# An order written by hand and an order worked out by a list scheduler: a hybrid mLSTM and convolution layer on eight cores

### What does this kernel compute?

```python
mod = jax.nn.silu(c) @ w_ada + b_ada
sh1, sc1, gt1, sh2, sc2, gt2 = jnp.split(mod[:, None, :], 6, axis=-1)
h = rmsnorm(x, g_norm_mix) * (1.0 + sc1) + sh1
proj = h @ w_in + b_in
xin, bg, cg, q, k, v, o, ig, fg, gate_c, gate_m = jnp.split(proj, ...)
y_conv = bg * causal_dwconv(cg * xin, conv_mix_w)          # width 3
hm = mlstm_chunkwise(q, k, v, ig, fg)                      # 4 heads, chunks of 128, state 128 x 256
hm = jax.nn.sigmoid(o) * rmsnorm(hm, mlstm_head_g)         # norm by head
z = jax.nn.sigmoid(gate_c) * (y_conv @ w_proj_conv) + jax.nn.sigmoid(gate_m) * (hm @ w_proj_mlstm)
x = x + gt1 * (z @ w_out)
h = rmsnorm(x, g_norm_ffn) * (1.0 + sc2) + sh2
a, gt = jnp.split(h @ w_up, 2, axis=-1)                    # 2816 each
x = x + gt2 * ((jax.nn.silu(causal_dwconv(a, conv_ffn_w)) * gt) @ w_down)
return rmsnorm(x, g_final)
```

### What does the change do?

The program is written as a graph and ordered afterwards. `Graph.op` and `Graph.dma` record a task with its reads and writes; `weigh` gives each a duration; `plan` is a list scheduler that picks, again and again, the task that can start first, on each engine by the program's order where several are ready (with 60 added for a change of ScalarE's table), and gives it a bank, a weight slot or a row buffer out of a `Pool`; `emit` then writes the instructions engine by engine with the waits. The orders are fixed at build time. The core of the new class:

```diff
+def weigh(e, said):
+
+    name, a, k = said
+    if name == "matmul":
+        n = free_elems(k["rhs"])
+        f = 4 if k["rhs"].dtype == F32 else 1
+        return max(n * f / 2400.0 + 0.0025, 0.026)
+    if name == "dma_start":
+        out = k["out"]
+        elems = out.shape[0] * free_elems(out)
+        return elems * 4 / 330e3
...
+    HOP = 0.13
+    DRAIN = 0.17
+    LAND = 2.0
+    MARGIN = 0.0
+    FIXED = ()
...
+                    swap = e == "act" and t.table is not None and t.table != table
+                    key = (at if at > now[e] + 0.02 else now[e], t.prio + (60 if swap else 0))
+                    if mine is None or key < mine[0]:
+                        mine = (key, at, t, spot, swap)
+                if mine is not None and (pick is None or mine[1] < pick[1]):
+                    pick = mine
...
+            if t.q is not None:
+                go = now[e] + 0.4
+                o = "pool" if e == "sp" else "sp"
+                share = min(max(line[o] - max(line[e], go), 0.0), t.bytes)
+                line[e] = max(line[e], go) + t.bytes + share
+                if share > 0.0:
+                    line[o] += share
+                t.end = line[e] + self.LAND
+            else:
+                t.end = now[e] + (self.DRAIN if e == "pe" else 0.0)
...
+            for fn, pre, _ in t.ins:
+                need = {}
+                for p, raw in pre.items():
+                    if p.e == e == "pe":
+                        continue
```

In the program's text itself the step loop, the copy of the mLSTM's outputs, the up projection's start and the prefix state change (each bank now gathers one block of features over all chunks, and the k projections come ahead of it):

```diff
             at_K(0)
+            at_A(0)
             for i in range(nsteps):
...
-                if i < nch:
-                    at_A(i)
-                    if i + 1 < nch:
-                        at_K(i + 1)
-                fillers(q1)
+                if i + 1 < nch:
+                    at_K(i + 1)
+                fillers(s0 + (s1 - s0) // 3)
                 if i < nch:
                     at_B(i)
-                fillers(q2)
+                if i + 1 < nch:
+                    at_A(i + 1)
+                fillers(s0 + 2 * (s1 - s0) // 3)
                 if i < nch:
                     at_C(i)
...
-                xb = next_run4()
...
-                S.op("act", lambda e: e.activation(out=Xs[0][0:p], in_=psum[0:p, xb:xb + 4, 0:257], func=AF.Copy),
-                     reads=r_bank[xb:xb + 4], writes=[r_Xs[0]])
...
+                    S.op("act", lambda e, h=h, xb=xb: e.activation(out=Xs[0][0:p, h, :], in_=psum[0:p, xb.i, 0:257], func=AF.Copy),
...
-                if j == 0:
-                    up_a(0, si_a, head)
-                    up_a(1, si_a, head)
-                    pend()
-                    pend = None
-                    up_a(0, si_a, tail)
-                    up_a(1, si_a, tail)
-                    continue
...
+                up_a(j, gsl[j // 4][0])
+                if j:
+                    up_g(j - 1, gsl[(j - 1) // 4][1])
```

More of the change, by code:

```diff
@@ L31, with __init__ @@
 class Res:
-    __slots__ = ("name", "w", "r")
-    def __init__(self, name):
+    __slots__ = ("name", "w", "r", "item")
+    def __init__(self, name, item=None):
         self.name = name
         self.w = None
-        self.r = {}
+        self.r = []
+        self.item = item
 def RL(name, n):
     return [Res(f"{name}{i}") for i in range(n)]
[L44 to L73, removed]
@@ new lines, with __init__ @@
+class Task:
+    __slots__ = ("id", "e", "ins", "pre", "allocs", "cost", "prio", "left", "kids", "start", "end", "count", "sem", "table", "q", "bytes", "done")
+    def __init__(self, tid, e, prio):
+        self.id = tid
+        self.e = e
+        self.ins = []
+        self.pre = {}
+        self.allocs = []
+        self.cost = 0.0
+        self.prio = prio
+        self.kids = []
+        self.start = None
+        self.table = None
+        self.q = None
+        self.count = 0
+        self.sem = None
@@ new lines, with __init__, op @@
+class Graph:
+    HOP = 0.13
[3 more added lines that the diff above has]
+    FIXED = ()
+    def __init__(self):
+        self.tasks = []
+        self.open = {}
+        self.bias = 0.0
+        self.reuses = {}
+    def op(self, e, fn, reads=(), writes=(), inc=True, after=()):
+        t = self.open.get(e)
+        if t is None:
+            t = Task(len(self.tasks), e, len(self.tasks) + self.bias)
+            self.tasks.append(t)
+        shape = Shape()
+        fn(shape)
+        c = weigh(e, shape.said)
+        if shape.said[0] == "activation":
+            t.table = TABLE.get(shape.said[2]["func"])
+        pre = {}
@@ L131, in reuse, with edge, dma @@
+        return t
+    def edge(self, t, p, raw, pre):
+        if p is not t:
+            pre[p] = pre.get(p, False) or raw
+    def dma(self, q, out, in_, reads=(), writes=(), after=(), **kw):
+        t = self.op(q, lambda e: e.dma_start(out=out(), in_=in_, **kw) if callable(out) else e.dma_start(out=out, in_=in_, **kw), reads, writes, after=after)
+        t.q = q
+        t.bytes = t.cost
+        t.cost = 0.7 if q == "pool" else 0.25
+        return t
     def reuse(self, news, olds):
@@ L506, in gate_front @@
                  reads=[rg, r_raw], writes=[rg])
[L507 to L508 removed]
+            b0, b1 = banks.new(), banks.new()
             lf = gmt["logf"][:, 0:ng]
[L510 to L512 removed]
@@ L531, in _build @@
+            S.op("act", lambda e: e.activation(out=gmr["arow"][:, 0:ng], in_=psum[0:1, b3.i, 0:ng], func=AF.Copy), reads=[b3.res], writes=[rg])
         r_wGp = Res("wGp")
@@ L726, in run_stage @@
+        def run_stage(st, r_h, hooks, after, ahead=None):
             chunks, tbs, groups = LAY[st]
```

1179 lines of the change are left out of this document (599 added, 580 removed).

### What did one profiled run look like?

The page is one execution under the profiler, slowest core; times in us unless marked ns, Lnnn a source line. Parts: engine busy times, 40 slices in busy tenths (PEclk is TensorE's granted clock), DMA queues, the critical chain, the costliest instruction groups (busy, mean ns, idle before and its releaser), DMA issues.

```text
span 1521.8 us, 21505 instructions; the slowest of 8 cores (1505.6 to 1521.8 us)
## 1 busy us (share of the span) xinstructions
PE 1302.5 (86%) x7662; PEld 701.2 (46%) x7662; DVE 702.8 (46%) x1355; ACT 561.7 (37%) x1039; POOL 67.9 (4%) x103
## 2 busy tenths in 40 slices
PE   0778996677799887799997999697899987999998
PEld 0444544454466543466654444343444433444433
DVE  1573342455543234556664424355642354555524
ACT  2562316634422113454433241654422134545202
POOL 1000000000001010000000000000000000000000
PEclk9989998988999998899999999899999998999999
DMA  9874123104077876343353584113145173433502
GB/s 179 229 175 83 14 43 57 28 4 80 8 118 114 143 118 165 85 84 56 56 111 90 146 168 82 28 28 58 28 82 91 33 168 70 83 56 56 98 0 111
DMA packets 35128, 130.38 MB, mean 86 GB/s; under 512 B 2764, under 2 KB 3020, under 8 KB 35024
## 3 DMA queue, kind: packets, MB, share of 16 engines
q0 software_dynamic: 24944, 93.74, 36.1%
q1 hardware_dynamic: 10080, 35.27, 6.7%
HBM read 214.34 MB, written 8.39 MB: 146 GB/s over the span
## 4 chain that ended last, share of the span: by engine, by line
PE 71%; ACT 10%; DVE 7%; DMA 7%; issue 4%; DVEq 0%; POOL 0%; ACTq 0%; POOLq 0%; SPq 0%
PE psum L483 46%; PE psum L1152 11%; PE psum L765 4%; DMA wslot<-w_in 3%; PE psum L1232 2%; ACT sqj L849 2%; PE psum L663 2%; PE psum L1048 2%; DMA wslot<-w_ada 1%; DVE arena L926 1%; ACT sqj L432 1%; ACT xnb L856 1%; PE psum L466 1%; DMA xt<-xin 1%; DMA wslot<-w_out 1%
## 5 line engine op out<-in xcount | busy, mean ns | idle before, releaser
L483 PE MATMUL psum<-arena,wslot 128*128 128x512 bf16 (+1 forms) x4640 | 844.6, 344 | 57.2 <-ACT arena L904 29.7
L483 PEld LDWEIGHTS psum<-arena,wslot 128*128 128x128 bf16 x4640 | 457.2, 99 | 431.0 <-issue 86.7
L1152 PE MATMUL psum<-wslot,arena 128*128 128x512 bf16 x704 | 161.9, 394 | 14.0 <-DVE wslot L1143 14.0
L1092 DVE SCALAR_TENSOR_TENSOR arena<-arena,pcol_t 128x1028 f32<-128x1028 f32 (+3 forms) x96 | 114.9, 1197 | 56.7 <-ACT arena L1089 51.7
L1152 PEld LDWEIGHTS psum<-wslot,arena 128*128 128x128 bf16 x704 | 70.7, 101 | 104.3 <-issue 27.7
L432 ACT ACTIVATE sqj<-arena 128x1024 bf16<-128x1024 f32 (+1 forms) x49 | 51.6, 1054 | 176.3 <-DVE arena L1155 111.2
L989 ACT ACTIVATE arena<-psum,pcol_t 128x512 bf16<-128x512 f32 (+1 forms) x80 | 47.9, 603 | 176.9 <-PE psum L483 175.8
L1094 ACT ACTIVATE arena<-arena 128x1028 f32<-128x1028 f32 (+3 forms) x48 | 47.4, 987 | 125.8 <-DVE arena L1092 125.7
L1048 PE MATMUL psum<-wslot,arena 128*128 128x512 bf16 (+1 forms) x272 | 65.2, 403 | 11.2 <-DVE wslot L1024 11.2
L997 DVE TENSOR_TENSOR arena<-psum,arena 128x512 bf16<-128x512 f32 (+1 forms) x40 | 23.3, 582 | 83.4 <-PE psum L483 83.4
L1079 ACT ACTIVATE arena<-psum 128x512 f32<-128x512 f32 (+1 forms) x110 | 52.3, 512 | 24.9 <-DVE arena L1076 12.8
(11 more groups left out here) (176 smaller groups left out, 1108.7 us busy)
## 6 DMA issues: line engine op xcount, KB each, us to landing
wslot<-w_in POOLq DMA_DIRECT2D x32, 1024.0 KB, 10.7
xt<-xin SPq DMA_DIRECT2D x31, 512.0 KB, 5.3
wslot<-w_ada POOLq DMA_DIRECT2D x12, 1024.0 KB, 15.0
wslot<-w_up_a POOLq DMA_DIRECT2D x10, 1024.0 KB, 9.6
wslot<-w_up_g POOLq DMA_DIRECT2D x10, 1024.0 KB, 12.8
arena<-xin SPq DMA_DIRECT2D x16, 512.0 KB, 18.1
wslot<-w_down POOLq DMA_DIRECT2D x8, 1024.0 KB, 9.2
y<-arena SPq DMA_DIRECT2D x16, 512.0 KB, 2.7
```

The lines of the kernel that those rows point to most:

```text
L483: S.op("pe", lambda e: e.matmul(psum[:, b, 0:n], lhsT=wv[:, k, wcol0:wcol0 + 128], rhs=src[:, k, t0:t0 + n], start=(k == 0), stop=(k == 7) ...
L1092: S.op("dve", lambda e: e.scalar_tensor_tensor(out=t3[:, e0:e1], in0=a_s[:, s_ + e0:s_ + e1], scalar=pcol[:, cw + s_:cw + s_ + 1], in1=t3[ ...
L1152: S.op("pe", lambda e: e.matmul(psum[:, b, :], lhsT=act_t[jj][:, t0:t0 + 128], rhs=wv[:, jj % 8, :], start=(jj == 0), stop=(jj == NFF - 1) ...
```

### How fast was the old version?

| | |
|---|---|
| median of 3 runs | 1528.11 us (1527.98 to 1528.61) |
| span of the profiled execution, slowest core (core 2) | 1521.8 us |
| spans of the eight cores | 1505.6 to 1521.8 us |
| TensorE, VectorE, ScalarE busy | 1302.5, 702.8, 561.7 us |
| granted TensorE clock, mean of the span | 0.941 of 2.4 GHz |

### What was expected?

Bound by order, not capacity: TensorE idles up to 219 us and then runs at a lower clock. Gains 45 + 28 + 17 + 10 + 8 + 5 + 8 = 121 off 1521.8 leave 1400.8, plus 6.3: 1407 us, range 1350 to 1465.

### Did it help?

The kernel now needs 11.4% less time.

The changed kernel takes 1353.47 us (median of 4 runs, 1352.28 to 1355.28) against 1528.05; the ratio is 0.886 (95% interval 0.8846 to 0.8874). Forecast were 1407, with a range of 1350 to 1465.

A forecast was written before the change was run, and what follows sets the result against it.

The forecast's parts named there:

- the prediction's first step: mLSTM, stage 0: scores follow the previous step's state update, so scaled state and masked scores are ready three projections ahead.
- The step at 15 us: mLSTM steps, both stages: 15 us each, ends 13.0 and 17.5, old 20.5; gains 45 in stage 0, 28 in stage 1.
- Rival 2: TensorE is filled: mLSTM steps of 13.3, out-projections at three quarters of their gap, front at 14; 1363 us, chance 0.20.
- The price of the waits on the own engine: mLSTM step: about 0.1 us gap per dependent pair, 0.16 against overlapping operations; eight pairs per engine give 1.3 a step.
- The rest: Merge and first up projection: taken as matmul-bound, gain 0 us (-4 and 4).
- half its gap: First output projection: 33.7 us in reach from idle and clock, half taken, 17 (8 and 26), as DMA is 0.80 busy.
- The front: Before the mLSTM steps: K weights up to 8 us later, k projections covering the gate chain; net gain 8 (-8 and 16).
- Rival 3: mLSTM conv steps: the clock stays down at 0.88, a step near 16.8, 27 us less gain; 1434 us, chance 0.08.
- Rival 1: mLSTM steps bound by the chain from Xs evacuation to normalised rows: 17.5 a step, 37 less gain, 1444 us; chance 0.14.
- Rival 4: Front loses: K weights 8 us late and nothing won back, 16 off the sum, 1423 us; chance 0.08.
- Rival 5: Weight tiles: planned landing 5.5 us too early holds up engine orders; slower if over 22 tiles late, 1535 or more; chance 0.05.
- the reserve of 2 us for chains: mLSTM step: allowance above the 13.0 us of TensorE work, for three engines near 13 and a frozen order, giving 15.

### Why the prediction held, and where it was off

The direction and the main mechanism were right: without the planned order the other edits gain nothing on the whole. Program order on every engine with all other edits kept is slower than before. Of those edits only the early scores were taken out under the scheduler, and that made no difference; by hand they are worth 1%. So the prediction's first step, that the scores win by standing three projections ahead, isn't needed for the gain: one projection ahead does as well once the other engines are ordered. What the copy by head, the finer waits, the free banks and the new prefix state add under the scheduler wasn't tried. The forecast was 53 us short of the gain, 48.6 of it in the span's terms (121 for 169.6), the other 5 in the 6.3 us that it added as time outside the span; that time is 1.2 to 1.4, and the rest was a quick profiled execution. Term by term, forecast and measured between the marks:

| | forecast | measured |
|---|---|---|
| front, to the first outputs | 8 | 9.0 |
| mLSTM steps, stage 0 | 45 | 57.4 |
| mLSTM steps, stage 1 | 28 | 38.5 |
| first output projection, up projection | 17 | 3.3 |
| second output projection, up projection | 10 | 15.3 |
| down 0 with the next q, k and v | 8 | 16.8 |
| down 1 to the end | 5 | 7.6 |
| the rest: last step to output projection, twice | 0 | 14.7 and 6.9 |

- **The step at 15 us was the largest error of size.** The terms behind it were right: 13.0 for TensorE (12.9 measured), less for the others (VectorE 11.2 busy, ScalarE 9.5). What I added to it, 2 us for a chain and a frozen order, isn't there. TensorE bounds the step (51.70 of 52.63), and the 15 steps are 1.5 shorter than forecast, 23 us. Rival 2, with steps of 13.3, was the nearest, and its 1363 came nearer to the result than the sum. That is in part luck: its steps came true, but the output projections, for which it had some 39 us, won 18.6, and its front 9 instead of 14; the 21.6 below, which it put at nothing, stand in their place.
- **The price of the waits on the own engine was near, and it costs next to nothing here.** Four masked scores took 1.12 us together before; three now take 1.25 with the same 0.34 each. That is a pitch of 0.26 from start to start (0.78 over three) against 0.45 (0.91 over two), so 0.19 each, and I had 0.16. The rule that the Trainium skill gives for copies, in "VectorE: DVE Perf Modes", section "The DRAIN you can't avoid", that a semaphore after each costs nothing extra, doesn't hold for these operations; the measurement decides. But TensorE is busy for 51.70 of the 52.63 us of four conv steps, so all waits on VectorE together cost those steps 0.93 us at most.

  The old scores, in the kernel before:

```profile
323.25 1.12 DVE L816 SCALAR_TENSOR_TENSOR arena<-psum,gm_wG,maskf 128x128 bf16<-128x128 f32 x4
```

  and the same operation, now L1027, in a step of the new one:

```profile
285.74 1.25 DVE L1027 SCALAR_TENSOR_TENSOR arena<-psum,gm_wG,maskf 128x128 bf16<-128x128 f32 x3
...
287.57 0.34 DVE L1027 SCALAR_TENSOR_TENSOR arena<-psum,gm_wG,maskf 128x128 bf16<-128x128 f32 x1
```

- **"The rest" was a gap in the reading.** I called the merge matmul-bound and read no row of it. From the last step's outputs to the output projection, 170.89 us, TensorE was idle for 13.6 and its clock was 0.97; now 3.1 and 1.00. With the same stretch of stage 1, which I left out likewise, that is 21.6 of the 48.6 us of shortfall.
- **The first output projection won far less than half its gap.** The reasons against were right in kind: it waits for transfers. They are those of the rows of x, though, more than w_out, for whose multiplication TensorE waits 2.8 us; VectorE, which adds the rows of x, waits for them from 478.28 to 600 us:

```profile
DVE arena L1248 <- DMA xt<-xin: 17.2, 4, 7.6
```

  TensorE is idle for 19.7 us from its first matmul to the down projection where it was 25.6 (the stretches from 478.28 and 559.47), and five buffers win 7.3 of it. Part of the difference is work that moved in, 32 transposes of the next stage (1304 matmuls for 1272; all transposes of the stretch take 10.75 us, 7.46 before), and so the 16.8 behind it looks better than it is.
- **The front was right by two errors.** K came later than I took it to (the first k projection at 60.24, up from 49.89, not 55 to 58), and the rest won more, since undoing that order alone gives 10.7 us back. That the two nearly cancel, 9.0 for 8, is luck.
- **Rival 3, a clock that stays down, didn't come.** The granted clock is 0.98 and 1.00 in the mLSTM stretches. Rival 1, the chain through ScalarE and VectorE, shows only where ScalarE is held to the text's order, as 15.7 and 15.1 a step, and there in part. Rival 4 came true in its first half only, K late, and the rest of the front made up for it. Rival 5 shows in the run with longer transfers, in one place, for 15.33 us; in the kernel as it stands no wait of TensorE for a weight's transfer after the start is above 1 us but the one for k. Its price was worked out from a wrong landing: the plan has 6.4 and 2.0 us for a tile, not 3.2 and 2.0, so a tile is planned 2.3 us too early, not 5.5, and by the rival's own sum 53 of the 70 tiles would have to be late, not 22.

That the planned order pays is shown by the three runs with fixed orders. That the out-projection's remaining idle time is a matter of transfers is shown in part by the buffers; with them VectorE still waits 16.1 us for rows of x in the same part, and the other 13.8 us weren't tried.

### What carries over to other kernels?

When TensorE waits in turn for two other engines that are each half idle, suspect the order first. Here a planned order came within 2% of the largest engine's sum of work in a step, at the full clock, and the reserve of 2 us for chains, which no row had shown to be longer than the step, wasn't there. Read every stretch of the table, the ones that seem full too; a few per cent of idle and clock in stretches left out made up 22 us here. Where many transfers can start at once, this scheduler goes by the text, and the number of buffers is the text's too: look at the first transfers of each queue, and at buffers for transfers that repeat, by hand. And before changing a planner's estimate, print what the plan makes of it: here the constants were misread by a factor of two.

### What I had not expected

The early scores, a main edit to the text, are worth nothing under the scheduler, which leaves them where the text has them (1352 without, 1353 with), while the text's own order without weaving is worse than the old one by 5.7%. A plan whose tiles land after a median of 30 us, where the traces have 10.7, made the program 84 us slower, and 1 us more or less until the landing moved no more than the measurement can tell. And 45 of the 170 us are TensorE's own work at a higher clock, with no matmul changed.
